# Position bias and attention sink: from a matmul into PSUM to VectorE instructions

## The chip, the cores and the metric

The program runs on all 8 cores of one Trainium2 chip. Cores do not exchange data: each holds one batch row's quarter of the prompt with its left context, and one sample row. The metric is the device time of the slowest core in microseconds; before the change it is 2659.13 us, the median of three runs (2638.02, 2659.13, 2660.07).

## The reference

Four layers of a hybrid encoder. Each layer normalises x, projects it to 4864 columns in nine groups, runs three head groups (a causal convolution, sliding-window attention, attention into 256 memory tokens), gates each with a SiLU, projects back and adds to x. The change touches only the scores of the window attention (16 query heads of 64 over 2 key heads, blocks of 64 frames, each reading 192 keys):

```python
def sink_attention(q, k, v, bias, mask, sinks):
    s = jnp.einsum('...ikgd,...jkd->...kgij', q, k).astype(jnp.float32) * SWA_SCALE + bias
    if mask is not None:
        s = jnp.where(mask, s, NEG_INF)
    sink = sinks.astype(jnp.float32).reshape(SWA_KV_HEADS, SWA_GROUP, 1, 1)
    m = jnp.maximum(jnp.max(s, axis=-1, keepdims=True), sink)
    p = jnp.exp(s - m)
    w = p / (jnp.sum(p, axis=-1, keepdims=True) + jnp.exp(sink - m))
    return jnp.einsum('...kgij,...jkd->...ikgd', w.astype(v.dtype), v)
```

`bias` depends on the relative position and the head alone, `sinks` on layer and head. The sample stream does the same with 16 queries and 144 keys.

## The kernel before

**Streams.** Each engine walks the same list of events, made by `make_plan`, and issues those that are its own. The list is sorted by a planned time: the large projections (`p`: a weight chunk of 128 columns times a tile of up to 512 frames, 16 matmuls of line 991; `mkv`: memory keys and values, lines 1005 and 1009; `o`: the output projection, lines 1158 to 1163) are laid end to end, and all small work is placed among them at even distances. Every engine executes its part in order, so an instruction that waits holds up all that stands behind it on its engine.

**Window attention.** Per layer there are 22, 20, 18 and 16 blocks `c`, and one item `s` for the sample. For a block there are four events `S` (index `j`), each for two query heads on either key head. On TensorE (lines 1051 to 1058) an `S` first writes the bias into a PSUM bank with the identity as weights: 386 columns, of which two (0 and 385) hold the sinks and 384 the position bias; then three matmuls of 192, 64 and 128 columns add the scores. VectorE (line 1539) takes the negated maximum over 193 columns for each of the two key heads in one reduce, so that a maximum includes its sink. ScalarE (line 1257) takes the exponentials of 192 columns, twice, with that value as its bias, sums them on the way (ACTIVATION_READ_ACCUMULATOR reads the sum out), and sets the bank free. After the fourth `S`: `D1` (line 1545, sink minus maximum), an exponential on ScalarE (line 1264), `D2` (sum, reciprocal and eight scalings: lines 1552, 1554, 1560), `T` (a transposing DMA from SP's queue, line 853), and `AV` (three matmuls, lines 1077 to 1079, evicted by ScalarE at line 1271). 304 events `S` belong to blocks and 4 to the sample.

**PSUM.** `S` and `MS` (the scores of the memory attention) take turns on banks 3 and 4; `p` turns on banks 0 to 2; `VT`, `AV`, `MA`, `mkv`, `CV` and `PW` on banks 5 and 6. A matmul that opens a bank waits until the bank's previous content has been read.

**What runs beside it.** The blocks of a layer are spread from the end of the query projection to about 14 us before the last gate projections. In the first half of that stretch TensorE projects memory queries, memory keys and values and the convolution's inputs. In the second half it projects the gates: ScalarE takes a tanh of each tile (`th`, line 1235), and VectorE multiplies it with the tile in PSUM (`gt`, lines 1449 and 1457) and with the heads' output (`gy`, lines 1469 and 1472). In that second half VectorE also builds the convolution's weights (line 1521), evicts the convolution (line 1597) and does the LayerNorm (lines 1624 to 1644).

**Set-up of bias and sink.** `biasP` ([128, 4, 386]) and `bias_s` ([128, 2, 145]) are loaded once, as bf16. Per layer the event `bs` copies the layer's sinks into the two columns of `biasP` and the first one of `bias_s` (lines 1381 and 1382, VectorE), once the last `S` of the layer before is done; the first `S` of a layer waits for it.

## Time and profile before

| what | value |
|---|---|
| median of three runs | 2659.13 us |
| lowest and highest run | 2638.02 and 2660.07 us |
| profiled execution, span of its slowest core (core 6) | 2639.7 us |
| spans of the 8 cores in it | 2603.4 to 2639.7 us |
| median span of cores 0 to 3, of cores 4 to 7 | 2627.2 us, 2621.8 us |
| mean granted TensorE clock of the cores | 0.953 to 0.962 |

The profiled execution comes with no time of its own beside the span of its slowest core, 2639.7 us. That stands 1.7 us above the lowest run and 19.4 us below the median, so the profile shows an execution like the lowest run. The page counts an engine as busy while one of its instructions is in flight; matmuls overlap, so the distance from one start to the next, which the timeline gives, is what a matmul costs TensorE.

### The profile page before, as it was taken

Reading aid. Unit: us, or ns where it says so; the run is one execution under the profiler, and the core shown is the slowest. Engines: PE = TensorE matmul, PEld = TensorE weight load, DVE = VectorE, ACT = ScalarE, POOL = GpSimd, SP = SyncE. Lnnn points to the kernel's source line nnn. Section 1 sums busy time; section 2 is a strip of 40 time slices with the busy share of each in tenths; the row PEclk is TensorE's granted clock in tenths of the full one; section 3 lists DMA queues with packets and bytes.
Section 4 is the critical chain, followed back from the end, with each engine's and each line's share of the span. In section 5 each row is a group of like instructions: output and inputs, shape, how many; then the busy total and the mean of one; then the engine's idle time right before and its main releaser. Section 6 shows DMA issues by size and latency. Waiting matters only on the chain.

```text
span 2639.7 us, 47272 instructions; the slowest of 8 cores (2603.4 to 2639.7 us)
## 1 busy us (share of the span) xinstructions
PE 2309.3 (87%) x14984; PEld 1341.8 (51%) x15104; DVE 1303.2 (49%) x2955; ACT 1023.9 (39%) x2966; POOL 281.2 (11%) x430
## 2 busy tenths in 40 slices
PE   4878998789999988888899999987899989887896
PEld 3435554344544554544455556554455566554564
DVE  5422666563344226765534434765534434665435
ACT  5533444441332334443234244444234234343333
POOL 1000111000002000110000200110000300110003
PEclk9989999899999999998999999998999999998998
DMA  9557556424766585564287668675388668574474
GB/s 233 110 58 106 108 111 113 105 51 96 201 173 132 84 128 105 111 117 75 58 199 195 143 107 139 116 120 105 56 191 202 133 99 132 99 133 83 94 149 162
DMA packets 346288, 325.45 MB, mean 123 GB/s; under 512 B 234368, under 2 KB 294208, under 8 KB 343488
## 3 DMA queue, kind: packets, MB, share of 16 engines
q0 software_dynamic: 42080, 141.60, 33.5%
q1 hardware_dynamic: 303968, 180.82, 28.3%
q8 instruction: 129, 2.11, 0.3%
q14 instruction: 111, 0.91, 0.1%
HBM read 356.06 MB, written 61.81 MB: 158 GB/s over the span
## 4 chain that ended last, share of the span: by engine, by line
PE 61%; DVE 12%; ACT 9%; DMA 9%; issue 8%; SPq 1%; DVEq 0%; ACTq 0%; POOL 0%; POOLq 0%
PE ps L991 32%; PE ps L1158 10%; PE ps L1163 9%; DMA hx<-hx 4%; ACT hx L1257 2%; DVE negm L1539 2%; DMA ud<-za 2%; DVE hx L1560 2%; PE ps L1142 2%; PE ps L1117 1%; DMA za<-ud 1%; ACT th L1315 1%; PE ps L1005 1%; PE ps L1051 1%; DVE gt L1457 1%
## 5 line engine op out<-in xcount | busy, mean ns | idle before, releaser
L991 PE MATMUL ps<-hx,ring 128*128 128x512 bf16 (+8 forms) x7247 | 1369.1, 346 | 33.2 <-DVE hx L1396 16.9
L991 PEld LDWEIGHTS ps<-hx,ring 128*128 128x128 bf16 x7328 | 718.1, 100 | 599.7 <-issue 71.6
L1257 ACT ACTIVATE hx<-ps,negm 128x192 bf16<-128x192 f32 x608 | 250.1, 417 | 433.6 <-DVE negm L1539 433.3
L1158 PE MATMUL ps<-gy,ring 128*128 128x448 bf16 (+4 forms) x1536 | 305.9, 334 | 0.0
L1163 PE MATMUL ps<-gy,ring 128*128 128x512 bf16 (+6 forms) x1497 | 297.7, 335 | 3.9 <-DVE gt L1457 1.8
L1539 DVE TENSOR_REDUCE negm<-ps 128x2 f32<-128x386 f32 (+1 forms) x308 | 169.1, 552 | 211.7 <-PE ps L1058 211.3
L1656 DVE TENSOR_TENSOR za<-ps,za 128x512 f32<-128x512 f32 (+6 forms) x192 | 112.4, 585 | 303.7 <-PE ps L1163 298.9
L1158 PEld LDWEIGHTS ps<-gy,ring 128*128 128x128 bf16 x1536 | 147.7, 97 | 116.0
L1163 PEld LDWEIGHTS ps<-gy,ring 128*128 128x128 bf16 x1536 | 143.4, 97 | 116.5 <-issue 5.0
L1330 ACT ACTIVATE hx<-za,par 128x448 bf16<-128x448 f32 (+4 forms) x144 | 94.2, 654 | 275.9 <-DVE za L1656 275.9
L1235 ACT ACTIVATE th<-ps 128x512 f32<-128x512 f32 (+6 forms) x192 | 98.0, 511 | 246.6 <-PE ps L991 243.9
L733 POOL DMA_DIRECT2D ring<-w_in_r x151 | 81.8, 543 | 1018.1 <-PE ps L991 813.3
L1457 DVE SCALAR_TENSOR_TENSOR gt<-th,ps 128x320 bf16<-128x320 f32 (+6 forms) x144 | 83.6, 581 | 195.4 <-ACT th L1235 195.2
L1142 PE MATMUL ps<-za,zb 128*128 128x352 bf16 (+7 forms) x256 | 55.1, 359 | 92.5 <-DVE za L1633 76.7
L1051 PE MATMUL ps<-biasP_s,identb 128*128 128x386 bf16 x304 | 101.2, 333 | 36.1 <-ACT hx L1257 33.5
L1560 DVE TENSOR_SCALAR hx<-hx,rec 128x192 bf16<-128x192 bf16 (+1 forms) x616 | 117.8, 266 | 8.6
L1257 ACT ACTIVATION_READ_ACCUMULATOR hx<-ps,negm 128x1 f32 x608 | 120.2, 198 | 0.0
L1219 ACT ACTIVATE gy<-ps 128x448 bf16<-128x448 f32 (+4 forms) x96 | 48.8, 508 | 175.0 <-PE ps L991 174.9
L1665 DVE TENSOR_TENSOR za<-za 128x320 f32<-128x320 f32 (+6 forms) x180 | 109.9, 610 | 5.5 <-ACT za L1341 5.1
L1286 ACT ACTIVATE zb<-ps,mneg 128x256 bf16<-128x256 f32 (+1 forms) x168 | 78.0, 471 | 82.4 <-DVE mneg L1567 82.3
L1521 DVE TENSOR_TENSOR za<-maskJ_s,wc 128x1280 bf16<-128x1280 bf16 x64 | 95.2, 1488 | 0.3 <-issue 0.3
L1341 ACT ACTIVATE za<-za 128x320 f32<-128x320 f32 (+6 forms) x180 | 95.3, 529 | 0.0
(184 smaller groups left out, 2398.9 us busy)
## 6 DMA issues: line engine op xcount, KB each, us to landing
ring<-w_in_r POOLq DMA_DIRECT2D x152, 512.0 KB, 6.9
ring<-w_out_r POOLq DMA_DIRECT2D x64, 512.0 KB, 6.7
ring<-w_mkv_r POOLq DMA_DIRECT2D x32, 512.0 KB, 8.4
xscr<-za SPq DMA_DIRECT2D x48, 256.0 KB, 3.3
xscr<-za SPq DMA_DIRECT2D x48, 232.0 KB, 6.8
za<-xb SPq DMA_DIRECT2D x8, 1024.0 KB, 12.6
za<-xscr SPq DMA_DIRECT2D x32, 256.0 KB, 6.7
za<-xscr SPq DMA_DIRECT2D x32, 232.0 KB, 5.7
```

The source lines that it names most:

```text
L991: mm = e.matmul(ps[:, 0:n], lhsT=wt[:, 128 * k:128 * k + 128], rhs=hT[:, k, t0:t0 + n], start=k == 0, stop=k == KC - 1)
L1051: e.matmul(ps[:, 0:386], lhsT=identb[:], rhs=biasP[:, j, :], start=True, stop=False)
L1142: mm = e.matmul(ps[:, 0:n2], lhsT=wpw[:, m, 128 * c:128 * c + 128], rhs=cbb_of(l, k)[:, c, :], start=c == 0, stop=c == 3)
L1158: e.matmul(ps[:, 0:nm], lhsT=w, rhs=y, start=False, stop=False)
L1163: mm = e.matmul(ps[:, 0:n], lhsT=w, rhs=y, start=k == 0, stop=k == KC - 1)
L1235: e.activation(out=t[:, 0:n], in_=ps[:, 0:n], func=AF.Tanh, scale=0.5).then_inc(th_set, 1)
L1257: x = e.activation(out=P[b][:, o:o + 192], in_=ps[:, 1 + 192 * kv:193 + 192 * kv], func=AF.Exp, bias=negm[b][:, q:q + 1], scale=1.0, accum ...
L1457: e.scalar_tensor_tensor(out=w[:, 0:n], in0=t[:, 0:n], scalar=1.0, in1=ps[:, 0:n], op0=ALU.add, op1=ALU.mult).then_inc(ps_done(ev), 1)
L1539: e.tensor_reduce(out=m, in_=sc, axis=AX, op=ALU.max, negate=True).then_inc(s_max, 1)
L1560: x = e.tensor_scalar(out=p, in0=p, scalar1=rec[a % 2][:, q:q + 1], scalar2=None, op0=ALU.mult)
L1656: e.tensor_tensor(out=x[:, 0:n], in0=ps[:, 0:n], in1=x[:, 0:n], op=ALU.add).then_inc(ps_done(ev), 1)
L1665: e.tensor_tensor(out=acc[:, a0:a0 + n], in0=acc[:, a0:a0 + n], in1=sqt[r % 2][:, 0:n], op=ALU.add).then_inc(acc_add, 1)
```

## The change

The identity matmul goes, and with it the two sink columns: the three score matmuls of an `S` now write columns 0 to 383, the first of them opening the bank. The mask matmuls of blocks 8 and 9 stay (the one on key head 1 now comes last). VectorE, in place of one reduce, issues for each key head one `tensor_tensor_reduce`: it reads 192 scores from PSUM and 192 bias values from SBUF, writes -(score + bias) back to the same place in PSUM, and keeps a running minimum that starts from the negated sink, which gives the negated maximum. That minimum comes out through a second instruction of its own. ScalarE takes the exponential with scale -1. The negated sinks are computed once per layer into `der`, which grows by ten columns; the event `bs`, its wait and its three copies go.

```diff
-    biasP = np.zeros((128, 4, 386), np.float32)
+    biasP = np.zeros((128, 4, 384), np.float32)
...
-        at(start[("p", l, 17, 0)] + 0.5, "bs", l)
...
+    mybir.codegen_inst_isa_subclasses(nc)
...
-    der = [sb("der%d" % i, [128, 20], F32) for i in range(2)]
+    der = [sb("der%d" % i, [128, 30], F32) for i in range(2)]
...
                     if j == 0:
-                        e.wait_ge(bs_set, l + 1)
+                        e.wait_ge(const_land, 96)
...
                     q = gB[:, j, c - 2].rearrange("p h q -> p (h q)")
                     ka, kb = 64 * c - 128, 64 * c
-                    e.matmul(ps[:, 0:386], lhsT=identb[:], rhs=biasP[:, j, :], start=True, stop=False)
+                    e.matmul(ps[:, 0:192], lhsT=q, rhs=kz0[:, ka:kb + 64], start=True, stop=False)
                     if c in (8, 9):
                         mr = mrow[:, c - 8, :]
-                        e.matmul(ps[:, 1:129], lhsT=onesD[:], rhs=mr, start=False, stop=False)
-                        e.matmul(ps[:, 257:385], lhsT=onesD[:], rhs=mr, start=False, stop=False)
-                    e.matmul(ps[:, 1:193], lhsT=q, rhs=kz0[:, ka:kb + 64], start=False, stop=False)
-                    e.matmul(ps[:, 193:257], lhsT=q, rhs=kz1[:, kb:kb + 64], start=False, stop=False)
-                    e.matmul(ps[:, 257:385], lhsT=q, rhs=kz1[:, ka:kb], start=False, stop=True).then_inc(done(ev), 1)
+                        e.matmul(ps[:, 0:128], lhsT=onesD[:], rhs=mr, start=False, stop=False)
+                    e.matmul(ps[:, 192:256], lhsT=q, rhs=kz1[:, kb:kb + 64], start=False, stop=False)
+                    x = e.matmul(ps[:, 256:384], lhsT=q, rhs=kz1[:, ka:kb], start=False, stop=c not in (8, 9))
+                    if c in (8, 9):
+                        x = e.matmul(ps[:, 256:384], lhsT=onesD[:], rhs=mr, start=False, stop=True)
+                    x.then_inc(done(ev), 1)
...
-                            x = e.activation(out=P[b][:, o:o + 192], in_=ps[:, 1 + 192 * kv:193 + 192 * kv], func=AF.Exp, bias=negm[b][:, q:q + 1], scale=1.0, accum_out=sums[b][:, q:q + 1])
+                            x = e.activation(out=P[b][:, o:o + 192], in_=ps[:, 192 * kv:192 * kv + 192], func=AF.Exp, bias=negm[b][:, q:q + 1], scale=-1.0, accum_out=sums[b][:, q:q + 1])
...
+                    e.tensor_scalar(out=d[:, 20:30], in0=p[:, 76:86], scalar1=-1.0, scalar2=None, op0=ALU.mult).then_inc(der_set, 1)
-                elif kind == "bs":
...
                     ps = full(e, ev)
-                    if c == "s":
-                        sc, m = ps[:].rearrange("p (k x) -> p k x", k=2)[:, :, 0:145], negm[a % 2][:, 0:2]
-                    else:
-                        sc, m = ps[:, 0:386].rearrange("p (k x) -> p k x", k=2), negm[a % 2][:, 2 * j:2 * j + 2]
-                    e.tensor_reduce(out=m, in_=sc, axis=AX, op=ALU.max, negate=True).then_inc(s_max, 1)
+                    e.wait_ge(der_set, l + 1)
+                    for kv in range(2):
+                        if c == "s":
+                            sc, b, q, o = ps[:, 256 * kv:256 * kv + 144], bias_s[:, kv, :], kv, 28 + kv
+                        else:
+                            sc, b, q, o = ps[:, 192 * kv:192 * kv + 192], biasP[:, j, 192 * kv:192 * kv + 192], 2 * j + kv, 20 + 2 * j + kv
+                        x = e.tensor_tensor_reduce(out=sc, in0=sc, in1=b, scale=-1.0, scalar=der[l % 2][:, o:o + 1], op0=ALU.add, op1=ALU.min, accum_out=negm[a % 2][:, q:q + 1])
+                    x.then_inc(s_max, 1)
```

The order of all other events stays as it was. On TensorE, at the first blocks of layer 0 (`hx` holds keys, `gy` queries, `biasP_s` the bias, `identb` the identity), there stood before:

```order
L1051 MATMUL ps<-biasP_s,identb 128x386
L1056 MATMUL ps<-hx,gy 128x192
L1057 MATMUL ps<-hx,gy 128x64
L1058 MATMUL ps<-hx,gy 128x128
L991 MATMUL ps<-hx,ring 128x512 x16
```

and now:

```order
L1049 MATMUL ps<-hx,gy 128x192
L1053 MATMUL ps<-hx,gy 128x64
L1054 MATMUL ps<-hx,gy 128x128
L991 MATMUL ps<-hx,ring 128x512 x16
```

One matmul of 386 columns is gone ahead of each three. On VectorE, among the gates of layer 0 (second half of the stretch), there stood before:

```order
L1539 TENSOR_REDUCE negm<-ps 128x2
L1457 SCALAR_TENSOR_TENSOR gt<-th,ps 128x448
L1469 TENSOR_TENSOR gy<-gt,gy 128x448
L1539 TENSOR_REDUCE negm<-ps 128x2
L1457 SCALAR_TENSOR_TENSOR gt<-th,ps 128x512
L1469 TENSOR_TENSOR gy<-gt,gy 128x512
```

and now (the row with `negm` alone is the read-out of the running minimum; 1447 and 1459 are the lines 1457 and 1469 of before):

```order
L1531 ISA ps,negm<-ps,biasP_s,der 128x192
L1531 ISA negm 128x1
L1531 ISA ps,negm<-ps,biasP_s,der 128x192
L1531 ISA negm 128x1
L1447 SCALAR_TENSOR_TENSOR gt<-th,ps 128x448
L1459 TENSOR_TENSOR gy<-gt,gy 128x448
L1531 ISA ps,negm<-ps,biasP_s,der 128x192
L1531 ISA negm 128x1
L1531 ISA ps,negm<-ps,biasP_s,der 128x192
L1531 ISA negm 128x1
L1447 SCALAR_TENSOR_TENSOR gt<-th,ps 128x512
L1459 TENSOR_TENSOR gy<-gt,gy 128x512
```

Four VectorE instructions stand where one stood, and the gates' work keeps its place behind them.

## Rows read from the trace of the kernel before

**Rows 1.** The page: busy time of each engine; the chain that ended last, by engine.

```profile
PE 2309.3 (87%) x14984; PEld 1341.8 (51%) x15104; DVE 1303.2 (49%) x2955; ACT 1023.9 (39%) x2966; POOL 281.2 (11%) x430
...
PE 61%; DVE 12%; ACT 9%; DMA 9%; issue 8%; SPq 1%; DVEq 0%; ACTq 0%; POOL 0%; POOLq 0%
```

**Rows 2.** Busy time by stretch: us, PE, PEld, DVE, ACT, POOL, granted clock, DMA.

```profile
140.00:350.00 210.00, 176.21 (x1144) 98.44 (x1152) 87.09 (x261) 82.08 (x303) 16.83 (x28) 0.93 0.65 98
350.00:484.00 134.00, 114.89 (x711) 61.77 (x716) 89.58 (x218) 59.41 (x204) 16.15 (x25) 0.95 0.60 111
...
1176.00:1250.00 74.00, 56.49 (x316) 32.28 (x321) 37.96 (x98) 31.34 (x96) 2.15 (x4) 0.84 0.39 73
1526.00:1690.00 164.00, 154.20 (x1123) 94.39 (x1130) 77.15 (x234) 73.32 (x273) 15.25 (x28) 0.99 0.70 117
1690.00:1850.00 160.00, 134.68 (x948) 81.53 (x959) 104.30 (x269) 73.18 (x248) 15.88 (x30) 0.96 0.65 115
```

**Rows 3.** The chain of waits by line: whole span, then 140:560, 870:1250, 1526:1850, 2116:2270.

```profile
by line: PE ps L991 32.1%; PE ps L1158 9.6%; PE ps L1163 9.4%; issue 7.5%; DMA hx<-hx 4.4%; ACT hx L1257 2.3%; DVE negm L1539 2.0%; DMA ud<-za 1.8%; DVE hx L1560 1.8%; PE ps L1142 1.5%; PE ps L1117 1.3%; DMA za<-ud 1.2%; ACT th L1315 1.2%; 
...
by line: PE ps L991 28.3%; issue 10.2%; DMA hx<-hx 9.7%; DVE negm L1539 3.9%; DMA ud<-za 3.9%; ACT hx L1257 3.9%; DVE hx L1560 3.2%; DMA za<-ud 2.2%; DVE za L1521 2.0%; DVE gt L1457 2.0%; PE ps L1117 1.7%; PE ps L1051 1.7%; ACT th L1235 1.7
...
by line: PE ps L991 35.3%; issue 9.1%; DMA hx<-hx 8.9%; ACT hx L1257 3.8%; DVE hx L1560 3.5%; DMA ud<-za 3.0%; DVE negm L1539 2.9%; PE ps L1117 2.8%; PE ps L1005 2.2%; DMA za<-ud 2.1%; PE ps L1051 2.1%; ACT th L1235 1.3%; PE ps L1142 1.3%; 
...
by line: PE ps L991 41.9%; issue 9.9%; ACT hx L1257 5.7%; DVE negm L1539 4.4%; PE ps L1051 3.0%; PE ps L1117 2.9%; DVE hx L1560 2.7%; PE ps L1009 2.3%; PE ps L1005 2.2%; ACT th L1235 1.8%; DVE za L1521 1.4%; DVE gt L1457 1.4%; PE ps L1056 1
...
by line: PE ps L991 28.6%; DMA hx<-hx 27.4%; PE ps L1005 5.7%; PE ps L1009 5.2%; issue 4.6%; DMA ud<-za 4.0%; DVE hx L1560 2.7%; DMA za<-ud 2.6%; PE ps L1051 2.0%; PE ps L1117 1.8%; ACT hx L1257 1.5%; DVE negm L1539 1.4%; PE ps L1092 1.0%; 
```

**Rows 4.** Groups by form: name, shape, count, busy us, mean ns, idle before and releaser.

```profile
L1051 PE MATMUL ps<-biasP_s,identb 128*128 128x386 bf16 x304 | 101.2, 333 | 36.1 <-ACT hx L1257 33.5 <-ACT zb L1286 1.3 <-issue 0.7
...
L1539 DVE TENSOR_REDUCE negm<-ps 128x2 f32<-128x386 f32 x304 | 167.3, 553 | 211.7 <-PE ps L1058 211.3 <-issue 0.2
```

**Rows 5.** Timeline of layer 0, first half: start, us, instruction, idle before and releaser.

```profile
148.22 0.56 DVE L1539 TENSOR_REDUCE negm<-ps 128x2 f32<-128x386 f32 x1 [3.23 <-PE ps L1058]
...
151.40 0.33 PE L1051 MATMUL ps<-biasP_s,identb 128*128 128x386 bf16 x1
151.56 0.25 PE L1056 MATMUL ps<-hx,gy 128*128 128x192 bf16 x1
```

**Rows 6.** Groups by form again: the nearest VectorE rows to the new instructions.

```profile
L1656 DVE TENSOR_TENSOR za<-ps,za 128x192 f32<-128x192 f32 x16 | 5.7, 358 | 7.4 <-DMA za<-xscr 4.0 <-PE ps L1163 2.6
...
L1644 DVE SCALAR_TENSOR_TENSOR gy<-ps,der,gy 128x256 bf16<-128x256 f32 x16 | 7.7, 483 | 2.9 <-PE ps L1142 2.4 <-issue 0.3
...
L1647 DVE SCALAR_TENSOR_TENSOR gy<-ps,der,gy 128x16 bf16<-128x16 f32 x16 | 3.6, 225 | 0.0
```

**Rows 7.** Timeline of VectorE around 605 us: instructions that follow each other without a wait.

```profile
604.64 0.16 DVE L1475 TENSOR_TENSOR gy<-gt,gy 128x16 bf16<-128x16 bf16 x1
604.72 0.58 DVE L1644 SCALAR_TENSOR_TENSOR gy<-ps,der,gy 128x352 bf16<-128x352 f32 x1
605.22 0.23 DVE L1647 SCALAR_TENSOR_TENSOR gy<-ps,der,gy 128x16 bf16<-128x16 f32 x1
```

**Rows 8.** The page's groups: ScalarE's read-out of its running sum.

```profile
L1257 ACT ACTIVATION_READ_ACCUMULATOR hx<-ps,negm 128x1 f32 x608 | 120.2, 198 | 0.0
```

**Rows 9.** The chain of waits by line in 534:548 (layer 0, gates).

```profile
by line: issue 22.0%; DVE gt L1457 18.0%; ACT hx L1257 16.5%; DVE negm L1539 16.1%; ACT th L1235 10.0%; DVE hx L1560 9.9%; DVE rec L1554 1.5%; DVE gy L1469 1.3%; DVE ske L1552 1.3%; ACT ske L1264 0.8%; DVEq L1456 0.6%; DVEq L675 0.6%; ACTq 
```

**Rows 10.** Line 1381's instructions: count, duration min/median/max, first and last start, form.

```profile
L1381 DVE CAST biasP_s<-par x8: 169/170/285, 122.5 to 2105.1; 128x4 bf16<-128x4 f32 x8
```

**Rows 11.** Waits, longest first: who waited for whom, us in total, times, longest.

```profile
ACT hx L1257 <- DVE negm L1539: 433.3, 259, 11.5
```

More of the change, by code:

```diff
@@ L1251, in _ @@
                     if c == "s":
-                        e.activation(out=P[b][:, 0:144], in_=ps[:, 1:145], func=AF.Exp, bias=negm[b][:, 0:1], scale=1.0, accum_out=sums[b][:, 0:1])
-                        e.activation(out=P[b][:, 256:400], in_=ps[:, 257:401], func=AF.Exp, bias=negm[b][:, 1:2], scale=1.0, accum_out=sums[b][:, 1:2]).then_inc(ps_done(ev), 1)
+                        e.activation(out=P[b][:, 0:144], in_=ps[:, 0:144], func=AF.Exp, bias=negm[b][:, 0:1], scale=-1.0, accum_out=sums[b][:, 0:1])
+                        e.activation(out=P[b][:, 256:400], in_=ps[:, 256:400], func=AF.Exp, bias=negm[b][:, 1:2], scale=-1.0, accum_out=sums[b][:, 1:2]).then_inc(ps_done(ev), 1)
                     else:
@@ L1371, in _ @@
                     e.tensor_scalar(out=d[:, 8:16], in0=p[:, 64:72], scalar1=0.25, scalar2=None, op0=ALU.mult)
-                    e.tensor_scalar(out=d[:, 16:20], in0=p[:, 72:76], scalar1=0.5, scalar2=None, op0=ALU.mult).then_inc(der_set, 1)
-                elif kind == "bs":
-                    l = ev[1]
-                    p = par[l % 2]
-                    if l > 0:
-                        full(e, ("S", l - 1, 23, 3))
-                        full(e, ("S", l - 1, 23, 2))
-                    e.wait_ge(const_land, 96)
-                    for kv in range(2):
-                        e.tensor_copy(out=biasP[:, :, 385 * kv], in_=p[:, 76:84].rearrange("p (j k) -> p j k", j=4)[:, :, kv])
-                    e.tensor_copy(out=bias_s[:, :, 0], in_=p[:, 84:86]).then_inc(bs_set, 1)
+                    e.tensor_scalar(out=d[:, 16:20], in0=p[:, 72:76], scalar1=0.5, scalar2=None, op0=ALU.mult)
+                    e.tensor_scalar(out=d[:, 20:30], in0=p[:, 76:86], scalar1=-1.0, scalar2=None, op0=ALU.mult).then_inc(der_set, 1)
                 elif kind == "nb":
```

24 lines of the change are left out of this document (11 added, 13 removed).

## The prediction

> **What bounds the kernel.** I read the page first, then the windows, then the chain of waits whole and by stretch. The page [rows 1] shows TensorE busy 87% of the span and 61% of the chain, VectorE 49% and 12%. So a microsecond taken from TensorE is worth something, but not all of it, and VectorE's work is no free cover either. Where the blocks of the window attention run, the windows [rows 2] show two kinds of stretch. In a first half (1526 to 1690) TensorE is busy 154.20 of 164 us and VectorE 77.15, less than half. In a second half (1690 to 1850, or 350 to 484), where gates, convolution and LayerNorm run, TensorE is down to 134.68 of 160 us and VectorE is up to 104.30 (65%). The chain by stretch [rows 3] says the same: from 1526 to 1850 the bias matmul (line 1051) holds 3.0% of it and the reduce (line 1539) 4.4%. Among the gates of layer 0 [rows 9] the chain has no TensorE line at all. It goes round between VectorE and ScalarE: tanh, gate multiply (18.0%), reduce (16.1%), exponentials (16.5%). Both ends of the trade are thus on the path, in different stretches.
>
> **Part 1, TensorE: the bias matmul goes.** Its row says 333 ns [rows 4], but matmuls overlap: at full clock the next one starts 0.16 us later [rows 5]. 304 of them are 49 us of TensorE. What counts is what of that is on the chain. By its shares [rows 3]: 1.7% of the 420 us from 140 on is 7.1, 2.1% of 380 is 8.0, 3.0% of 324 is 9.7, 2.0% of the 154 us from 2116 on is 3.1: **-28 us**. The other 21 us lie ahead of waits for VectorE, ScalarE or a transposing DMA, which would only grow longer. The most that could come is all 49 us, if every wait behind it shrank too.
>
> **Part 2, VectorE: four instructions for one.** The trace of before has no instruction of this kind, so each price is bounded.
>
> The main instruction reads 192 f32 from PSUM, a bf16 tensor from SBUF and a scalar per partition. The low end is a plain TENSOR_TENSOR of 192 columns with one side in PSUM, 358 ns [rows 6]. Nearer is SCALAR_TENSOR_TENSOR at lines 1644 and 1647, which has just these three operands: 483 ns at 256 columns and 225 at 16 [rows 6], thus 1.075 ns a column and 414 ns at 192. I take 414. That it writes to PSUM, and that it is a program of its own kind, no row prices.
>
> The read-out writes one value per partition. ScalarE's own read-out takes 198 ns [rows 8], a VectorE instruction of 16 columns 0.16 us [rows 7]; I take 0.16.
>
> Instructions that follow without a wait overlap: the 0.58 us at 604.72 is followed 0.50 us later, the 0.16 us at 604.64 after 0.08 [rows 7]. So each hides 0.08 us of itself. An S now takes 0.33 + 0.08 + 0.33 + 0.16 = 0.91 us from start to s_max, against 0.55 for the reduce [rows 4]: **+0.36 us each**. With the low prices and free read-outs it is 0.28 + 0.36 = 0.64, or +0.09. With nothing overlapping and 0.20 for a read-out it is 2 x (0.414 + 0.198) = 1.22, or +0.67.
>
> The Trainium skill (VectorE: DVE Perf Modes, The DRAIN you can't avoid) says that the next operation is not issued until the pipe of the one before has emptied, and its rules for authors ask for fewer operations rather than fewer semaphores. The rows above show starts inside the row before by 0.08 us. Taken strictly, that rule is the third rival below.
>
> How many are on the path: line 1539 has 2.0% of 2639.7 us of the chain [rows 3], 53 us, at 0.553 us that is 95 of the 304. 95 x 0.36 = **+34 us**. The other 209 are covered. In the first halves an S has room: VectorE had been idle 3.23 us before the reduce at 148.22 [rows 5], so 0.36 us is hidden under the 16 matmuls that follow. If that cover went, all 304 would cost 109 us. In the second halves the cover is thin, since VectorE already works 65% of the time. I let 22 more events, about a quarter of what I take to be off the chain there, come onto it: 22 x 0.36 = **+8 us**. This is a choice, not a count.
>
> Who stands behind the longer instruction: on VectorE the gate multiply, which frees a bank of the projections; on ScalarE the exponentials, which wait for the reduce 259 times [rows 11], and behind them, in order, the tanh of the next tile; on TensorE the S two turns later, which needs the bank (33.5 us of waits before line 1051 [rows 4]). There TensorE arrives 0.16 us earlier and the bank comes 0.36 us later.
>
> **Part 3, small things together.** Twelve copies of the sinks (0.17 us each [rows 10]) leave VectorE and four small negations come. None is near the path: layer starts have the whole query projection to cover them. Exponentials with scale -1 do as much work as before; mask matmuls and DMAs keep their number; the bias tables lose two columns. 0 us. If the cover went it would be 2 us back.
>
> **Sum.** -28 + 34 + 8 = +14 us on the profiled execution's 2639.7, thus 2654. The median of the runs stands 19.4 us above that execution, and two of three runs lie there; on the median 2659.1 + 14 = **2673 us**, 0.5% slower, which is within what can be told from no change (1%, 27 us).
>
> **Rivals.**
> 1. *TensorE's gain wins.* The read-outs are hidden and the scalar operand costs nothing. Then 95 x 0.09 = 9 against 28: -19 us, 2640. All 49 us of matmul with it would give -40. For it: TensorE has 61% of the chain. Against: the three-operand rows are dear, and a chain of before with 95 reduces exists in the new program too, so -19 is about as far as it goes. Chance 0.2, of which 0.08 faster by over 1%.
> 2. *The ring of VectorE and ScalarE among the gates sets the pace.* Place: the second halves. Price: the main instruction a tenth dearer than its neighbours' rows, or more events than 22 dragged onto the chain. At +0.45 us per S with 50 events more: 145 x 0.45 - 28 = +37 us, 2696. It decides from about 0.37 us per S with 50 events more, where the loss passes 27 us. For it: rows 9, with no TensorE in the ring. Chance 0.22.
> 3. *No overlap.* The four instructions run one after the other, +0.67 us: 117 x 0.67 - 28 = +50 us, 2709. For it, besides the rule of the page named above: no row here shows a read-out on VectorE, and it must follow its main instruction's last element. Against: rows 7 and the start of ScalarE's rows. Chance 0.1.
> 4. *The clock falls.* Where TensorE is busy 56.49 of 74 us the granted clock is 0.84, where it is busy 154.20 of 164 it is 0.99 [rows 2]. With bias matmuls gone and longer waits, second halves could go from 0.95 to 0.88 (more time at 1.2 GHz in place of 2.4): some 7% of about 400 us of TensorE there, +20 us or so on top: 2693 to 2700. Chance 0.05.
> 5. *It does less than it says*: both sides off the path, within 5 us of before, 2659. Against: both lines have shares of the chain. Chance 0.03, within 1%.
>
> **Numbers.** My forecast, +14 with 0 to +27 or a little over, has 0.4. Within 1% lie most of it (0.36), 0.12 of the first rival and the fifth (0.03): 0.51. Slower: 0.22 + 0.1 + 0.05 and 0.04 of the forecast: 0.41. Faster: 0.08. The range goes from the first rival's 2640 to past the third's 2709, with some room for the median of a few runs that spread over 22 us: 2638 to 2722.
>
> **What would show it.** (a) The new main row near 414 ns and the read-out near 160, starts 0.33 and 0.08 apart; above 450 or without overlap it is rival 2 or 3. (b) TensorE busy down by some 90 us, since its row says 333 ns, while the chain loses only about 28. (c) VectorE's busy time up by about 0.36 x 304 = 109 us. (d) First halves (1526 to 1690 and the like) shorter by about 0.16 us per S, second halves longer. (e) The chain's share of the S line on VectorE up from 2.0% to about 4%. (f) Granted clock by stretch as before; a drop below 0.9 in second halves is rival 4. The prediction is wrong in its count if the second halves grow by far more than 0.36 us per S, and wrong in its sign if the new main row is at or below 358 ns with hidden read-outs.

## The result, and the profile after

The changed kernel takes 2681.09 us (median of 20 runs); the kernel before takes 2651.14 us in the same comparison. The ratio is 1.007, with a 95% interval of 1.0048 to 1.0092: **19 us slower (13 to 24)**. The forecast was 2673 us and +14 us, "same" within 1%. The total came out near; the two large terms of the sum did not, and most of what follows is about them.

Two measures are used below, and both leave out what ran in a slower state that has nothing to do with the kernel (one run of the changed kernel took 2929 us, with a granted clock of 0.79 on one die in place of 0.95); the two medians above still hold such runs. One is the ratio just named. The other, called "die" below, is the mean, over the dies that are left, of the median span of a die's four cores; it is 2627 us for the kernel before, good to about 2 us, and it exists also where too few runs are left for a ratio. By it the change costs 17 us.

The page of after (busy time, share of the span and instructions of each engine; then the chain by engine), beside [rows 1]:

```profile
PE 2272.3 (85%) x14677; PEld 1312.7 (49%) x14796; DVE 1375.2 (52%) x3871; ACT 1022.3 (38%) x2966; POOL 278.2 (10%) x430
...
PE 57%; DVE 14%; DMA 9%; ACT 9%; issue 8%; SPq 1%; DVEq 1%; POOL 0%; ACTq 0%; POOLq 0%
```

TensorE's busy time fell by 37 us, not by the 101 us of the bias matmul's row: busy is the time in which any matmul is in flight, and those rows overlapped their neighbours. VectorE's rose by 72 us for 916 more instructions. TensorE's share of the chain fell by 4 points and VectorE's rose by 2.

The new groups by form (name, shape, count, busy us, mean ns, idle before and releaser), beside [rows 4]:

```profile
L1531 DVE CUSTOM_DVE_ANT_0 ps<-ps,biasP_s,der 128x192 f32<-128x192 f32 x608 | 230.0, 422 | 161.2 <-PE ps L1054 126.7 <-PE ps L1056 33.6 <-issue 0.9
...
L1531 DVE DVE_READ_ACCUMULATOR2_ANT negm<- 128x1 f32 x616 | 87.9, 143 | 0.0
...
L1049 PE MATMUL ps<-hx,gy 128*128 128x192 bf16 x304 | 75.0, 249 | 54.1 <-ACT hx L1256 50.6 <-ACT zb L1285 2.3 <-issue 0.7
```

The main instruction takes 422 ns (414 was forecast), the read-out 143 (160). Line 1049 now opens the bank, and waits 50.6 us for exponentials where line 1051 waited 33.5 [rows 4].

One `S` in the timeline of after (start, us, instruction, idle before and releaser):

```profile
147.56 0.22 PE L1054 MATMUL ps<-hx,gy 128*128 128x128 bf16 x1
...
148.00 0.42 DVE L1531 CUSTOM_DVE_ANT_0 ps<-ps,biasP_s,der 128x192 f32<-128x192 f32 x1 [2.80 <-PE ps L1054]
148.34 0.14 DVE L1531 DVE_READ_ACCUMULATOR2_ANT negm<- 128x1 f32 x1
148.34 0.42 DVE L1531 CUSTOM_DVE_ANT_0 ps<-ps,biasP_s,der 128x192 f32<-128x192 f32 x1
148.68 0.14 DVE L1531 DVE_READ_ACCUMULATOR2_ANT negm<- 128x1 f32 x1
148.91 0.42 ACT L1256 ACTIVATE hx<-ps,negm 128x192 bf16<-128x192 f32 x1 [0.60 <-DVE negm L1531]
```

and the same `S` before, around the reduce at 148.22 in [rows 5]:

```profile
147.89 0.22 PE L1058 MATMUL ps<-hx,gy 128*128 128x128 bf16 x1
...
148.87 0.42 ACT L1257 ACTIVATE hx<-ps,negm 128x192 bf16<-128x192 f32 x1 [0.40 <-DVE negm L1539]
```

The first read-out starts at 148.34 together with the second main instruction: between two main instructions it takes no time of its own. So an `S` is 0.82 us from start to end (148.00 to 148.82), not 0.91. But it starts later: last matmul's end at 147.78, start at 148.00, thus 0.22 us; before it was 148.11 to 148.22, thus 0.11. From the last matmul's end to the first exponential are 1.13 us (147.78 to 148.91); before they were 0.76 (148.11 to the exponential at 148.87). That is +0.37 us.

The same stretches of layer 1 up to its gates and of layer 0 among its gates, before and after (us, then busy time and count of PE, PEld, DVE, ACT, POOL, then granted clock, DMA share, GB/s). They are cut at the same events in both kernels: the first exponential of a layer's `S`, the first tanh of its gates, the last exponential. Before:

```profile
871.50:1109.30 237.80, 209.87 (x1421) 122.80 (x1432) 114.54 (x323) 97.54 (x365) 24.89 (x41) 0.96 0.67 107
...
401.80:557.90 156.10, 129.84 (x722) 67.53 (x730) 93.28 (x224) 67.31 (x216) 10.19 (x17) 0.91 0.52 100
```

After:

```profile
863.90:1110.40 246.50, 203.45 (x1368) 118.60 (x1381) 126.28 (x479) 97.06 (x365) 24.88 (x41) 0.93 0.62 105
...
392.90:553.50 160.60, 127.47 (x698) 65.08 (x707) 101.11 (x319) 67.12 (x217) 10.19 (x17) 0.91 0.56 97
```

In both stages TensorE has less to do and VectorE more, and both became longer on these cores. It is not so in every layer: layer 0's stretch ahead of its gates became shorter.

```profile
141.00:401.80 260.80, 221.91 (x1450) 123.87 (x1461) 123.58 (x355) 104.53 (x388) 25.44 (x41) 0.95 0.64 99
```

```profile
141.60:392.90 251.30, 218.25 (x1396) 120.67 (x1405) 137.26 (x523) 104.31 (x389) 25.34 (x41) 0.95 0.65 103
```

In the first stage shown, that of layer 1, the granted clock also fell, from 0.96 to 0.93: more of the stretch was run at 1.2 GHz in place of 2.4.

Cores differ in a stage. So from here on a stage is given as the median over the 8 cores of the profiled execution, summed over the four layers. The cores scatter by about 13 us (standard deviation) ahead of the gates and by about 3 among them, so a difference of two kernels is good to some 7 us ahead of the gates and to some 2 us among them. "Ahead" has 200 of the 304 block `S`, "gates" has 104.

| kernel | ahead of the gates | gates | all the rest |
|---|---|---|---|
| before | 883.3 | 528.1 | 1211.7 |
| after | 888.0 | 550.1 | 1208.6 |
| tensor_side | 869.1 | 529.6 | 1210.5 |
| vector_side | 893.4 | 546.3 | 1210.1 |
| vector_side_zero | 892.3 | 547.4 | 1215.2 |
| first_half | 869.2 | 526.1 | 1213.1 |
| second_half | 878.6 | 551.9 | 1212.0 |
| one_wait | 880.3 | 546.3 | 1211.4 |
| one_instruction | 869.6 | 534.3 | 1211.6 |
| two_reduces | 909.6 | 564.2 | 1214.0 |
| two_biases | 899.9 | 531.2 | 1212.1 |
| first_half_one | 869.3 | 529.6 | 1211.7 |
| short_reduce_gates | 879.6 | 512.6 | 1214.0 |
| both_stages | 870.4 | 511.8 | 1215.2 |

**The loss of 22 us sits among the gates.** Ahead of them the change is even as far as the table can tell (+5, good to 7), and outside the attention it is -3.

The chain among the gates of layer 0 in after, 534:548, beside [rows 9]:

```profile
by line: issue 21.4%; ACT hx L1256 19.4%; DVE gt L1447 17.5%; DVE ps L1531 10.8%; DVE hx L1553 9.9%; ACT th L1234 9.6%; DVE negm L1531 4.0%; DVE rec L1547 1.5%; DVE gy L1462 1.3%; DVE ske L1545 1.3%; ACT ske L1263 0.8%; DVEq L1446 0.6%; DVE
```

It is the same ring of VectorE and ScalarE, again without TensorE. The 16.1% of the reduce have become 10.8 + 4.0 (main instruction and read-out): the reduce and its successors take about the same part of one turn of the ring; that the turn itself became longer is read from the longer stage, not from this line.

The waits of TensorE in after (who waited for whom: us in total, times, longest):

```profile
PE ps L1141 <- DVE za L1626: 79.2, 15, 10.3
PE ps L1076 <- DMA hx<-hx: 68.7, 15, 15.8
PE ps L1049 <- ACT hx L1256: 50.6, 38, 4.0
```

and one of them before (1077 is the line 1076 of after):

```profile
PE ps L1077 <- DMA hx<-hx: 46.1, 11, 15.3
```

These are the slowest core of either execution. By the median over the cores, TensorE's waits for the transposing DMA went from 49 to 60 us and those for a bank held until the exponentials from 41 to 61.

The last lines of the view of the cores, before and then after (median span and mean granted clock of each die):

```profile
die 0 (median of its cores): 2627.2 us, clock 0.959
die 1 (median of its cores): 2621.8 us, clock 0.960
```

```profile
die 0 (median of its cores): 2645.1 us, clock 0.953
die 1 (median of its cores): 2640.0 us, clock 0.951
```

### The profile page after: what moved, and what is told of

Same layout as the page of the kernel before. It is cut to its first block, busy times and chain, and to the rows that moved or that the text cites. A ratio compares the mean times of both kernels' runs of the same rounds, so it can differ in the third digit from the quotient of the medians.

```text
span 2669.1 us, 47871 instructions; the slowest of 8 cores (2633.7 to 2669.1 us)
## 1 busy us (share of the span) xinstructions
PE 2272.3 (85%) x14677; PEld 1312.7 (49%) x14796; DVE 1375.2 (52%) x3871; ACT 1022.3 (38%) x2966; POOL 278.2 (10%) x430
## 4 chain that ended last, share of the span: by engine, by line
PE 57%; DVE 14%; DMA 9%; ACT 9%; issue 8%; SPq 1%; DVEq 1%; POOL 0%; ACTq 0%; POOLq 0%
PE ps L991 30%; PE ps L1157 9%; PE ps L1162 9%; DMA hx<-hx 5%; ACT hx L1256 3%; DVE ps L1531 2%; DVE hx L1553 2%; DMA ud<-za 2%; DMA za<-ud 1%; PE ps L1141 1%; ACT th L1314 1%; PE ps L1116 1%; ACT th L1234 1%; DVE gt L1447 1%; DVE hx L1666 1%
## 5 line engine op out<-in xcount | busy, mean ns | idle before, releaser
L1531 DVE CUSTOM_DVE_ANT_0 ps<-ps,biasP_s,der 128x192 f32<-128x192 f32 x608 | 230.0, 422 | 161.2 <-PE ps L1054 126.7
L1049 PE MATMUL ps<-hx,gy 128*128 128x192 bf16 x304 | 75.0, 249 | 54.1 <-ACT hx L1256 50.6
```

The source lines that it names most:

```text
L1531: x = e.tensor_tensor_reduce(out=sc, in0=sc, in1=b, scale=-1.0, scalar=der[l % 2][:, o:o + 1], op0=ALU.add, op1=ALU.min, accum_out=negm[a ...
```

## The experiments

My theory after the result: the bias matmul was worth much less than 28 us because what waits behind it only waits longer, and the VectorE term is carried by the gates alone. The rival: both terms are as forecast, and the difference is noise.

### The two sides apart: tensor_side and vector_side

tensor_side takes the matmul away and leaves VectorE's single reduce, now over 384 columns. Bias and sink are then missing from the scores (and the sink from the maximum). Its edit against the changed kernel:

```diff
-                    e.wait_ge(der_set, l + 1)
-                    for kv in range(2):
...
-                        x = e.tensor_tensor_reduce(out=sc, in0=sc, in1=b, scale=-1.0, scalar=der[l % 2][:, o:o + 1], op0=ALU.add, op1=ALU.min, accum_out=negm[a % 2][:, q:q + 1])
-                    x.then_inc(s_max, 1)
...
+                        sc, m = ps[:, 0:384].rearrange("p (k x) -> p k x", k=2), negm[a % 2][:, 2 * j:2 * j + 2]
+                    e.tensor_reduce(out=m, in_=sc, axis=AX, op=ALU.max, negate=True).then_inc(s_max, 1)
```

> Only TensorE's side of the change: no identity matmul, and VectorE keeps one reduce over 2 x 192 columns; bias and sink are left out of the maximum, and the bias of the scores altogether. Theory (the chain's shares add up): 28 us less than before, ratio 0.989. Rival A (waits take it back): 10 us or less, 0.996 and above. Rival B (all 304 matmuls are on the path): 49 us, 0.982. Reduces of 192 columns per head should last as long as those of 193.

Measured: ratio 0.9971 [0.9946, 0.9997], -8 us; die -8.5. **The term was -28.** By stages it is -14 (good to 7) ahead of the gates and +1.5 among them. Layer 0 among its gates (windows, then the chain of that stretch):

```profile
397.30:552.00 154.70, 123.03 (x695) 63.49 (x703) 93.06 (x224) 67.18 (x217) 10.16 (x17) 0.92 0.59 99
```

```profile
by line: PE ps L991 16.6%; issue 14.4%; DMA hx<-hx 12.3%; ACT hx L1256 7.3%; DVE negm L1529 7.0%; ACT th L1234 5.9%; DVE gt L1447 4.6%; DVE hx L1550 4.2%; DVE za L1511 3.7%; ACT zb L1285 1.9%; PE ps L1141 1.7%; ACT za L1316 1.3%; DVE za L16
```

TensorE is busy 6.8 us less than in the same stretch before (129.84), and the stretch is 1.4 us shorter. The same chain before, over the whole of that stretch (401.8:557.9), has no transposing DMA among its lines shown:

```profile
by line: issue 17.1%; PE ps L991 13.7%; DVE negm L1539 7.4%; ACT hx L1257 6.6%; DVE gt L1457 5.3%; ACT th L1235 4.5%; DVE hx L1560 4.2%; DMA za<-ld 4.0%; DVE za L1521 3.6%; DVE za L1624 2.8%; DMA ld<-lst 2.4%; ACT za L1317 2.2%; ACT th L131
```

The wait for the transposing DMA on tensor_side's slowest core, and its dies:

```profile
PE ps L1076 <- DMA hx<-hx: 74.1, 15, 16.6
```

```profile
die 0 (median of its cores): 2614.4 us, clock 0.953
die 1 (median of its cores): 2609.3 us, clock 0.954
```

That core has the longest such wait of the eight (45 to 74 us at this line, 30 to 55 before). By the median over the cores the waits for the transposing DMA grew from 49 to 57 us, and those for the exponentials from 41 to 45: TensorE comes to them earlier and finds them as late as ever. In all, 49 us of matmuls were taken away; TensorE's busy time fell by 37 us, its idle time grew by 28, and the profiled execution became 9 us shorter (means over the cores). And the granted clock is 0.953, where it was 0.959, although VectorE's work is unchanged: taking work from TensorE alone lowered it.

vector_side is the changed kernel with a bias matmul put back in front, so the bias is added twice. Its edit against the changed kernel:

```diff
-                    e.matmul(ps[:, 0:192], lhsT=q, rhs=kz0[:, ka:kb + 64], start=True, stop=False)
+                    e.matmul(ps[:, 0:384], lhsT=identb[:], rhs=biasP[:, j, :], start=True, stop=False)
+                    e.matmul(ps[:, 0:192], lhsT=q, rhs=kz0[:, ka:kb + 64], start=False, stop=False)
```

> Only VectorE's side: the new instructions as in the change, but the identity matmul of 384 columns stays too, so the bias is added twice. Theory: 117 events x 0.36 us = 42 us over before, ratio 1.016; and since the two sides are nearly additive, tensor_side and vector_side together should give the change's +14 to +20. Rival (the loss comes only because TensorE got faster and now meets the bank earlier): under 20 us, 1.007.

Measured: too few runs for a ratio; die +22, give or take 3. Since adding the bias twice changes which values are near the maximum, the same was built with a matmul of zeros in that place, which adds nothing to the scores. The line that differs from vector_side:

### vector_side_zero

```diff
-                    e.matmul(ps[:, 0:384], lhsT=identb[:], rhs=biasP[:, j, :], start=True, stop=False)
+                    e.matmul(ps[:, 0:384], lhsT=identb[:], rhs=zerob[:, :, 0:384], start=True, stop=False)
```

> vector_side with zeros as the moving data of the identity matmul, so that the output is the reference's; it repeats the measurement of VectorE's side alone, whose first one had too few comparable runs. Theory: +22 us as the median spans of vector_side said, ratio 1.008. Rival, the prediction's own term: +42 us, 1.016.

Measured: ratio 1.0113 [1.0071, 1.0155]; die +30. The VectorE term was +42 (34 + 8). Alone it measures +22 to +30, between the two expectations, and the two versions do not agree better than that. By stages 18 to 19 us are among the gates and 9 to 10, good to 7, ahead of them. The sides add up: -8.5 + 22 to 30 is +14 to +22, and the whole change measures +17.

### The stages apart: first_half and second_half

The kernel before with the changed form for the blocks whose first `S` stands ahead of the first gate projection (first_half), or for the others (second_half).

```diff
+    def on_dve(l, c):
+        return c != "s" and (place[("S", l, c, 0)] < place[("p", l, 8, 0)]) == True
...
+                    if on_dve(l, c):
+                        e.matmul(ps[:, 1:193], lhsT=q, rhs=kz0[:, ka:kb + 64], start=True, stop=False)
```

(and `== False` for second_half). In both, VectorE waits for `der_set` at the first `S` of a block only, where the changed kernel waits at all four.

> The kernel before, with the new VectorE form and without the identity matmul only in the 200 events S that are planned ahead of the layer's first gate projection; the other 104 and the sample as before. Theory: 20 us of bias matmul on the chain go there, 23 reduces on the chain there grow by 0.36 us (+8): 12 us less than before, ratio 0.9955. Rival (VectorE's length costs everywhere alike): +5 to +10 us, 1.003.

> The mirror image: the new form only in the 104 events S from the layer's first gate projection on. Theory: 8 us of bias matmul go, some 73 reduces on the chain grow by 0.36 us and a few more join: +20 to +26 us over before, ratio 1.009. Rival (cost everywhere alike): a third of the change's loss, +5 us, 1.002.

Measured: first_half 0.9965 [0.9927, 1.0003], die -8.4; second_half 1.007 [1.0038, 1.0102], die +20.5. **The change gains where TensorE is the fuller engine and loses where VectorE and ScalarE hand work to each other**, with the same instructions for each `S`. second_half alone is as slow as the whole change: its gates take 551.9 us, those of after 550.1. The sum of the two is +12 against +17, two standard errors apart; the three waits per block that both leave out (one_wait, below) would lie on that side.

### Slopes: two_reduces and two_biases

Each doubles one instruction of the kernel before. two_reduces writes its first result to a place that nobody reads.

```diff
+                    e.tensor_reduce(out=dmy[:, k:k + 2], in_=sc, axis=AX, op=ALU.max, negate=True)
                     e.tensor_reduce(out=m, in_=sc, axis=AX, op=ALU.max, negate=True).then_inc(s_max, 1)
```

> The kernel before with each S's reduce issued twice, the first into a scratch tile: +0.47 us of VectorE ahead of every maximum, nothing else changed. It measures how many of the 304 S are on the path. Theory (95 on the chain, 22 more join): 117 x 0.47 = 55 us, ratio 1.021. Rival (the chain's count is too high or low by half): 27 or 82 us, 1.010 or 1.031.

Two reduces in its timeline of VectorE:

```profile
151.52 0.55 DVE L1541 TENSOR_REDUCE dmy<-ps 128x2 f32<-128x386 f32 x1
151.99 0.55 DVE L1542 TENSOR_REDUCE negm<-ps 128x2 f32<-128x386 f32 x1
```

The second starts 0.47 us after the first, so an `S` was lengthened by 0.47 us. Measured: 1.0232 [1.017, 1.0294]; die +59. 59 / 0.47 = 125 of the 304 `S` are paid for in full; the forecast counted 95 + 22 = 117. By stages: 36 us among the gates, as much as 77 of their 104, and 26 us ahead of them, as much as 56 of 200. This slope holds all that follows from a later maximum, the clock included (its share is worked out below). On two cores of one die of this execution a part of layer 0 ran at a granted clock of 0.81, which the medians over eight cores blunt but do not remove.

two_biases issues the bias matmul twice; the second overwrites the first.

```diff
+                    e.matmul(ps[:, 0:386], lhsT=identb[:], rhs=biasP[:, j, :], start=True, stop=True)
                     e.matmul(ps[:, 0:386], lhsT=identb[:], rhs=biasP[:, j, :], start=True, stop=False)
```

> The kernel before with each block's identity matmul issued twice, the second one overwriting the first: +0.163 us of TensorE per S, nothing else changed. Since tensor_side gave back only 8 of the 28 us that the chain's share promised, this asks for the slope on the other side. Theory (the chain's TensorE stretches have slack behind them that takes gains but not losses): +28 to +49 us, ratio 1.011 to 1.018. Rival (the slope is as flat upward as downward): +8 us, 1.003.

Its groups by form:

```profile
L1051 PE MATMUL ps<-biasP_s,identb 128*128 128x386 bf16 x304 | 100.9, 332 | 32.1 <-ACT hx L1258 28.8 <-ACT zb L1287 2.0 <-issue 0.7
L1052 PE MATMUL ps<-biasP_s,identb 128*128 128x386 bf16 x304 | 100.9, 332 | 0.0
```

Measured: 1.0047 [1.0012, 1.0082]; die +17. 304 x 0.163 us (the distance of the starts) is 50 us more for TensorE, and 17 of them, a third, reach the end: +16.6 ahead of the gates and +3 among them. TensorE's idle time shrank by 18 us (mean over the cores), little of it before line 1051: 28.8 us, 33.5 in [rows 4]. Its dies:

```profile
die 0 (median of its cores): 2644.2 us, clock 0.962
die 1 (median of its cores): 2653.5 us, clock 0.961
```

More work for TensorE came with a higher granted clock, less work with a lower one. The mean over all the dies of which "die" is made says the same: 0.962 for two_biases, 0.958 before, 0.952 for tensor_side and 0.951 for after.

### The granted clock

To price it I summed, over all matmuls that started while the granted clock was 1.2 GHz, their columns at one per cycle of 2.4 GHz: the time that such columns lose at half the clock (mean over the cores of the profiled execution; two means differ by chance by about 3 us; stretches at 0.81 in two_reduces and both_stages are left out).

| kernel | lost at 1.2 GHz, us |
|---|---|
| two_biases | 64.4 |
| before | 68.1 |
| short_reduce_gates | 69.0 |
| first_half_one | 72.1 |
| first_half | 73.3 |
| both_stages | 73.5 |
| tensor_side | 77.1 |
| after | 79.3 |
| vector_side_zero | 80.4 |
| second_half | 80.9 |
| two_reduces | 86.0 |

TensorE ran at 1.2 GHz for 218 us before and 258 us after. What the table gives is an upper bound for each: where TensorE waits next anyway, a slower matmul costs nothing. The order is not simply that of TensorE's idle share, which is largest in after (14% of the span) and 13% in second_half. Up to 9 of the 20 us by which tensor_side missed its forecast are here, and up to 11 us of after's loss. Of these 11, some 10 are ahead of the gates and 5 among them, with 4 less elsewhere.

### The wait and the second instruction: one_wait and one_instruction

one_wait asks for `der_set` at the first `S` of a block only.

```diff
-                    e.wait_ge(der_set, l + 1)
+                    if j == 0:
+                        e.wait_ge(der_set, l + 1)
```

> The changed kernel, but VectorE waits for the negated sinks only ahead of a block's first S, in place of all four. In the changed kernel's trace the first new instruction starts 0.22 us after the last score matmul's row ends, before the change the reduce started 0.11 us after it. Theory: the second wait, an instruction of its own for VectorE's queue, is that 0.11 us; without it three of four S start 0.1 us earlier, 0.75 x 117 x 0.11 = 10 us less than the change, +8 us over before, ratio 1.003. Rival: the 0.11 us belongs to the new kind of instruction; the time stays at 1.007.

The start after the last matmul's end is 0.148 us in its trace (median of some 70 events), 0.216 in after, 0.106 in tensor_side. So the wait costs 0.07 us per `S` and the new instruction itself another 0.04. In the total it was not seen: die 2644.4 against 2643.9 for after, with too few runs for a ratio. The stages of its profiled execution do show it, 7.7 us less than after ahead of the gates (good to 7) and 3.8 among them (good to 2). 95 to 125 events at 0.07 would be 7 to 9 us; the measurement is good to about 2.7. **Expected and not found in the total**; the two readings disagree, and it stays open whether the 0.07 us counts.

one_instruction has that, and one instruction of 384 columns for both key heads of an `S`, so that the two rows of exponentials share one shift. Softmax does not depend on the shift, so a shared one changes nothing in what is computed as long as no exponential overflows and no head's sum vanishes: the shift is now the larger head's maximum, and the running minimum starts from one of the two sinks only. That holds for this data and is not guaranteed for any.

```diff
-                    for kv in range(2):
...
-                            sc, b, q, o = ps[:, 192 * kv:192 * kv + 192], biasP[:, j, 192 * kv:192 * kv + 192], 2 * j + kv, 20 + 2 * j + kv
+                    for kv in range(2 if c == "s" else 1):
...
+                            sc, b, q, o = ps[:, 0:384], biasP[:, j, :], j, 20 + 2 * j
```

> As one_wait, and each S of a block has one new instruction of 384 columns over both key heads, whose common minimum serves both exponentials and both sinks (any common shift gives the same softmax). Theory: 0.42 us + 192 columns x 1.04 ns = 0.62 us for the main row, 0.68 us with the read-out in place of 0.82, so 0.25 us per S less than the change: 117 x 0.14 + 10 = 26 us less than it, 8 us less than before, ratio 0.997. Rival (what costs is TensorE's meeting with the banks, not VectorE's length): 1.005 as the change.

Its timeline of VectorE at the first `S`:

```profile
148.86 0.63 DVE L1532 CUSTOM_DVE_ANT_0 ps<-ps,biasP_s,der 128x384 f32<-128x384 f32 x1 [2.94 <-PE ps L1054]
149.40 0.14 DVE L1532 DVE_READ_ACCUMULATOR2_ANT negm<- 128x1 f32 x1
```

Start to end of the read-out is 0.68 us, against 0.82. From matmul to exponential are 0.92 us, against 1.13 in after and 0.76 before. Measured: 1.0006 [0.9969, 1.0043]; die -2, thus 19 us better than after. 19 / 0.21 = 90 events, against the forecast's 117. One instruction in place of two, with the waits of one_wait gone, makes the change neutral; how the 19 us divide between the two is not shown.

### Each form where it pays: first_half_one, short_reduce_gates, both_stages

first_half_one is first_half with the single instruction of 384 columns; among the gates the kernel before is untouched.

```diff
+                        sc, b, o = ps[:, 1:385], biasP[:, j, 1:385], 20 + 2 * j
+                        e.tensor_tensor_reduce(out=sc, in0=sc, in1=b, scale=-1.0, scalar=der[l % 2][:, o:o + 1], op0=ALU.add, op1=ALU.min, accum_out=negm[a % 2][:, j:j + 1]).then_inc(s_max, 1)
```

> first_half with the single 384-column instruction of one_instruction in its 200 events S; the 104 later ones and the sample as before. Theory: the stretch ahead of the gates gains what tensor_side gained there (14 us by its trace) and pays 0.16 us per S instead of 0.37 on the way from TensorE to ScalarE: 10 to 14 us less than before, ratio 0.9955. Rival (TensorE's gain in that stretch is capped by the transposing DMAs): 8 us as first_half, 0.997.

Its groups by form, both ways side by side:

```profile
L1557 DVE CUSTOM_DVE_ANT_0 ps<-ps,biasP_s,der 128x384 f32<-128x384 f32 x200 | 123.3, 620 | 173.3 <-PE ps L1060 131.6 <-PE ps L1064 41.3
...
L1563 DVE TENSOR_REDUCE negm<-ps 128x2 f32<-128x386 f32 x104 | 57.1, 551 | 1.0 <-PE ps L1074 0.8
```

VectorE idles 173.3 us before the 200 new instructions and 1.0 us before the 104 reduces among the gates: room in one stage, none in the other. The trace of before says it too, once the reduce's group [rows 4] is asked for by stretch; layer 0, 141:401.8, then 401.8:557.9:

```profile
L1539 DVE TENSOR_REDUCE negm<-ps 128x2 f32<-128x386 f32 x55 | 30.3, 554 | 74.8 <-PE ps L1058 74.8
```

```profile
L1539 DVE TENSOR_REDUCE negm<-ps 128x2 f32<-128x386 f32 x32 | 17.7, 552 | 0.1
```

The prediction read the group over the whole span (211.7 us of idle time before 304) and gave the cover of one event at 148 us as its example. Measured: 0.9916 [0.9877, 0.9956]; die -13. **It is faster than both kernels**, by 0.8% of the one before, and computes the same thing under the condition named for the shared shift.

short_reduce_gates lets the maximum among the gates look at every seventh column and the two sinks only (56 of 386). The shift is then a partial maximum: softmax is unchanged as long as the exponentials do not overflow, which holds for this data and is not guaranteed for any.

```diff
+                        if place[("S", l, c, 0)] > place[("p", l, 8, 0)]:
+                            sc = ps[:, 0:386:7].rearrange("p (k x) -> p k x", k=2)
```

> The kernel before, but in the 104 events S from the first gate projection on the reduce looks at every seventh column only (28 per head with its sink; any shift gives the same softmax), 0.34 us less of VectorE per S; TensorE unchanged. Theory (VectorE and ScalarE's ring sets the pace among the gates; the stretch gained nothing from a shorter TensorE): 104 x 0.34 x 0.5 to 0.75 = 18 to 26 us less, most of it in that stretch, ratio 0.992. Rival (losses count there, gains do not, as something else is next in line at once): under 8 us, 0.997.

Its two forms of the reduce:

```profile
L1542 DVE TENSOR_REDUCE negm<-ps 128x2 f32<-128x386 f32 x200 | 109.9, 553 | 214.1 <-PE ps L1059 213.7 <-issue 0.2
L1542 DVE TENSOR_REDUCE negm<-ps 128x2 f32<-128x56 f32 x104 | 21.3, 207 | 1.0 <-PE ps L1059 0.8
```

Measured: 0.9909 [0.9873, 0.9944]; die -16, all of it among the gates (528.1 to 512.6). 104 x 0.346 us is 36 us less for VectorE, of which 16 came: in this direction the ring gives way to another bound, as the next run shows.

both_stages puts the two together: to first_half_one it adds

```diff
                         sc, m = ps[:, 0:386].rearrange("p (k x) -> p k x", k=2), negm[a % 2][:, 2 * j:2 * j + 2]
+                        if place[("S", l, c, 0)] > place[("p", l, 8, 0)]:
+                            sc = ps[:, 0:386:7].rearrange("p (k x) -> p k x", k=2)
```

> first_half_one and short_reduce_gates together: TensorE relieved where it bounds, VectorE where the ring bounds. Theory (the stages are independent): the sum of both, 28 to 38 us less than before, ratio 0.988. Rival (the second stretch waits for the first's leftovers, or for the transposing DMAs): no better than the larger of the two alone.

Measured: 0.9873 [0.9821, 0.9925]; die -33, give or take 4, and -13 - 16 is -29. Layer 0 among its gates (window), and the chain in its 510:524, as far from the end of that stage as 534:548 is in [rows 9]:

```profile
386.20:533.90 147.70, 127.79 (x722) 66.66 (x720) 82.41 (x224) 68.16 (x217) 10.16 (x17) 0.92 0.57 103
```

```profile
by line: PE ps L997 87.6%; PE ps L1067 4.7%; PE ps L1072 2.4%; PE ps L1074 1.6%; PE ps L1093 1.5%; PE ps L1095 1.5%; PE ps L1094 1.5%; PE ps L1073 0.8%
```

With 11 us less on VectorE the stretch is 8.4 us shorter on these cores, and **where the chain had no TensorE line it now has nothing else**. These are 14 of 148 us. Over the whole stretch of layer 0 TensorE's part grew as well, but did not take all:

```profile
by line: PE ps L997 30.8%; issue 12.1%; DMA za<-ld 4.7%; DVE za L1539 3.8%; PE ps L1158 3.6%; DVE za L1654 2.9%; DVE hx L1590 2.6%; DVE za L1663 2.4%; ACT za L1334 2.3%; ACT th L1251 2.2%; ACT hx L1274 2.2%; ACT th L1332 2.2%; ACT zb L1303 
```

The projections (line 997, line 991 before) have 30.8% where they had 13.7%. The bias matmul (line 1067) has 4.7% in the short piece, where it had none: it may be worth something there in this kernel, which no run tests.

## Why the prediction was right or wrong

**The total.** +14 forecast, +19 measured (+17 by the dies), for the reason given in its outline: TensorE's gain is smaller than VectorE's loss, and the loss sits among the gates. But that it is near is luck, since two misses nearly cancel: the TensorE term was 20 us too good, the VectorE term 12 to 20 us too bad.

**Part 1, the TensorE term (-28): the step that failed.** Measured -8 (tensor_side), and -8.4 for first_half, which also carries the VectorE side there. The chain's shares were read as what comes back. They are the most that can come back while no other path is close. Three things took the rest:
- Among the gates the bias matmul held 5.6 us of the chain (1.0, 2.3, 1.6 and 0.7 in the four layers), and none came back. The ring beside it is as long. [Rows 9] showed a ring without TensorE; the prediction quoted it and still let the share count.
- `AV` and `S` then wait longer: 49 to 57 us for the transposing DMA and 41 to 45 for the exponentials, 28 us more idle time of TensorE in all. The prediction said so of "the other 21 us"; it held for most of the 28 too.
- The clock, up to 9 us.

two_biases shows the same from the other side: 17 of 50 us, a third.

**Part 2, the prices.** Main instruction 422 ns (414), read-out 143 (160): the rows of lines 1644 and 1647 [rows 6] carried over well; the writing to PSUM and the program of its own kind made at most these 8 ns together. The overlap was mis-sized: a read-out between two main instructions costs 0, not 0.08, so 0.82 us and not 0.91. The start was not priced at all: +0.11 us, 0.07 of it by the added wait for `der_set`. The net from matmul to exponential is +0.37 against +0.36, by two errors of opposite sign, which is luck again.

**Part 2, the count (95 + 22).** two_reduces gives 125 for a delay of 0.47 us, so the count holds for a long delay. At the change's own size it was too high: 117 x 0.36 = 42 was forecast, +22 to +30 measured for 0.37 us, thus 60 to 81 events. one_instruction, with the TensorE side's -8.5 taken off, is +6.5 for 0.16 us, 41 events. So the first part of a delay seems to be hidden by slack and the later part not. Why the step between them is as steep as that, the runs do not say; the granted clock (80.4 and 86.0 us lost) explains at most some 6 us of it.

**Part 3 (0).** Outside the attention the stages moved by -3 us, which does not speak against it. The added wait for `der_set` was not among its small things; it shows in the start of each `S`, and whether in the total stays open.

**The rivals.** The third, no overlap, falls: starts are 0.34 us apart for rows of 422 ns. The strict reading of the rule that was set beside it (the Trainium skill, VectorE: DVE Perf Modes, The DRAIN you can't avoid) would have made an `S` 2 x (0.422 + 0.143) = 1.13 us long; it is 0.82. Another section of that page, Two Vector instructions with no wait between them, counts an operation with an accumulator output as two instructions and lets one that is not held start early, and the rows agree with this one (148.34 twice). The second, the ring among the gates, was right in its place and wrong in its price: it asked for 145 x 0.45 = 65 us of VectorE, and that side measured 22 to 30. The fourth, the clock, was given 0.05 and is partly true: 0.959 to 0.952, up to 11 us. It was looked for among the gates, where layer 0's windows above have 0.91 in both kernels; over all layers and cores it fell in both stages, from 0.922 to 0.906 among the gates and from 0.968 to 0.954 ahead of them. The first falls with tensor_side: the gain alone is -8, so no price of the VectorE side could have made -19.

**The signs.** (a) Prices met, overlap not. (b) Missed: TensorE's busy time fell by 37, not 90; the working itself had the starts 0.16 us apart, and 304 x 0.16 = 49 was the number to take. (c) Missed: +72, not +109; latency was used for busy time. The rows of main instruction and read-out overlap, and busy time counts only once. (d) Half met: gates +22, but the stretches ahead not shorter (+5 by the medians, good to 7). (e) Near: the chain of after,

```profile
by line: PE ps L991 29.9%; PE ps L1157 9.5%; PE ps L1162 9.3%; issue 8.4%; DMA hx<-hx 5.1%; ACT hx L1256 2.6%; DVE ps L1531 2.5%; DVE hx L1553 2.2%; DMA ud<-za 1.6%; DMA za<-ud 1.5%; PE ps L1141 1.4%; ACT th L1314 1.3%; PE ps L1116 1.2%; AC
```

has 2.5% for the main instruction, with the read-out 3.1% (83 us), where about 4% was forecast. (f) Missed by a little: the clock fell.

## What to carry to other kernels

Weigh a trade between two engines stage by stage, and ask in each how long the engine that gets the work idles before it: 74.8 us before 55 reduces is room, 0.1 us before 32 is none; then change only the stage with room. A line's share of the chain bounds what its removal brings; where a ring without that engine runs beside it, count nothing, and of the rest about a third here. Doubling an instruction gives the number of events that are on the path for a delay of its length; a shorter delay meets fewer. One wide instruction with a shared shift beats two narrow ones where the data allow that shift, since a longer row costs little (0.42 us at 192 columns, 0.63 at 384).

## What the runs showed of the hardware that was not expected

- VectorE's read-out of an accumulator (143 ns by its row) starts in the same moment as the next main instruction (148.34 both). It adds time only at the end of a series, 0.14 us.
- Doubling the columns of the fused instruction from 192 to 384 raises the row from 422 to 620 ns and start-to-start from 0.34 to 0.54 us: 1.03 ns a column, on top of 0.22 us in the row and 0.14 us from start to start.
- A second semaphore to wait for, long since reached, delays a VectorE instruction's start by 0.07 us (0.216 against 0.148).
- Taking 49 us of matmuls out of stretches in which TensorE also waits for others lowered its mean granted clock (0.959 to 0.953), and adding 50 raised it (0.962). Up to a fifth of what was taken away came back as matmuls at 1.2 GHz.
